# Prompt index scores and top-k moved into the cached-key stage of a two-layer hybrid decoder step

### What is the reference?

```python
def dsa_block(q, iq, iw, qpos, kidx, gather_kv, topk):      # heads A
    s = jnp.einsum('bthd,bld->bthl', iq, kidx)              # 4 index heads x 64
    score = jnp.einsum('bth,bthl->btl', iw, jax.nn.relu(s))
    score = jnp.where(admissible[None], score, NEG)
    _, idx = lax.top_k(score, topk)                         # prompt: 128, samples: 256
    valid = idx <= qpos[None, :, None]
    k_sel, v_sel = gather_kv(idx)
    logits = jnp.einsum('btjgd,btnjd->btjgn', qg, k_sel) * (HEAD_DIM ** -0.5)
    logits = jnp.where(valid[:, :, None, None, :], logits, NEG)
    p = jax.nn.softmax(logits, axis=-1)
    ...

def mlstm_scan(q, k, v, ig, lf, c0, n0, m0):                # heads C, "matrix memory"
    ...
        b = jnp.cumsum(fc, axis=1)                          # the gate sums
        logw = jnp.where(causal, b[:, :, None, :] - b[:, None, :, :] + ic[:, None, :, :], -jnp.inf)
        log_inter = b + m[:, None, :]
        mt = jnp.maximum(log_inter, jnp.max(logw, axis=2))
    ...
```

### What was edited?

The index products of the prompt, their ReLU, the weighted sum, the causal mask (GpSimd) and the top-k move from the token loop to between the 32 units of the cached-key stage. The choice is kept as a uint8 mask UNSEL instead of a float bias, and the token loop applies it in one operation per head. The transposes of the gate rows, the gate logs, their cumulative sum, the running maximum and its exponential move to the same stage. GpSimd takes over the rest part of two more weight tiles. In the token loop the head order is changed, and the gate steps are dealt out anew: per t from 32 to 46 steps before, 52 after; fewer steps in the stage of cached values and in the loop over heads. The broadcast of the samples' selection comes after the last projection and 16 gate steps.

```diff
-BY_POOL = NPROJ + NG - CUT - 2
+BY_POOL = NPROJ + NG - CUT
 STEPS = 16
-LAST, PAST_P = 16, 24
-IN_TM = [30, 36, 42, 48, 54, 60, 66, 72, 76, 80, 84, 88]
-CUM, ROWS, SEL, DOTS = 96, 104, 108, 112
-IN_R = [DOTS + 2 * (s + 1) for s in range(8)]
-LOOP = [(IN_R[-1] + 28 * v + 12, IN_R[-1] + 28 * v + 28) for v in range(8)]
-IN_T = [[10, 8, 8, 6], [10, 8, 14, 8], [10, 8, 16, 8], [10, 8, 20, 8]]
+LAST, PAST_P = 16, 32
+IN_TM = [PAST_P + 4 * (i + 1) for i in range(11)]
+SEL, DOTS = 80, 88
+IN_R = [DOTS + 3 * (s + 1) for s in range(8)]
+LOOP = [(IN_R[-1] + 24 * v + 10, IN_R[-1] + 24 * v + 24) for v in range(8)]
+IN_T = [[14, 14, 10, 14] for t in range(NT)]
...
 # TensorE
+                def index_product(n):
+
+                    t, h = divmod(n, 4)
+                    p0, w = 64 * (h % 2), 128 * (t + 1)
+                    if n >= 3:
+                        pe.wait_ge(*ix_relu.nth(l, n - 3))
+                    finish(mm(PS[:, n % 3, 0:w], F[p0:p0 + 64, IQ + h // 2, 128 * t:128 * t + 128],
+                              F[p0:p0 + 64, IKD, 0:w], start=True, stop=True), ix_done)
+
                 pe.wait_ge(*q_pad.nth(l, 0))
+                for t in range(NT):
+                    ins = nc.tensor.transpose(PS[:, 3, t * 128:(t + 1) * 128], F[:, SM, t * 128:(t + 1) * 128], ident)
+                finish(ins, sm_tm)
                 for u in range(NU):
...
                     ins.then_inc(tile_used.sem, 1)
+                    if 1 <= u <= 16:
+                        index_product(u - 1)
+                    if u == 8:
+                        pe.wait_ge(*sm_cin.nth(l, 0))
...
+                        finish(ins, sm_cum)
+                    elif u == 16:
+                        pe.wait_ge(*sm_rt.nth(l, 0))
...
+                        finish(ins, sm_tr)
+                pe.wait_ge(*ix_relu.nth(l, 15))
+                pe.wait_ge(*sm_g.nth(l, 0))
                 for c in range(CUT, NPROJ):
                     project(c)
...
-                    elif c == NPROJ - 3:
-                        pe.wait_ge(*sx_sel.nth(l, 0))
...
-                        finish(ins, sx_bc)
...
                 fill(LAST)
+                pe.wait_ge(*sx_sel.nth(l, 0))
...
+                finish(ins, sx_bc)
+                fill(PAST_P)
                 pe.wait_ge(*sa_p.nth(l, 0))
...
-                pe.wait_ge(*sm_cin.nth(l, 0))
-                pe.wait_ge(*tm_ready.nth(l, 11))
...
-                finish(ins, sm_cum)
-                fill(CUM)
-                pe.wait_ge(*sm_rt.nth(l, 0))
...
-                finish(ins, sm_tr)
-                fill(ROWS)
...
 # TensorE, token loop
-                    for h in range(4):
-                        p0 = 64 * (h % 2)
-                        if h >= 2:
-                            pe.wait_ge(*ix_relu.nth(l, 4 * t + h - 2))
-                        elif t:
-                            pe.wait_ge(*at_trc.nth(l, 4 * t - 2 + h))
-                        finish(mm(PS[:, 2 * (h % 2), 0:w], F[p0:p0 + 64, IQ + h // 2, 128 * t:128 * t + 128],
-                                  F[p0:p0 + 64, IKD, 0:w], start=True, stop=True), ix_done)
...
                     for h in range(2):
-                        pe.wait_ge(*ix_relu.nth(l, 4 * t + 2 + h))
+                        if t:
+                            pe.wait_ge(*at_trc.nth(l, 4 * t - 2 + h))
                         attend(h)
                     fill(TO_T[t][0])
+                    for h in range(2, 4):
+                        pe.wait_ge(*at_max.nth(l, 4 * t + h - 2))
+                        attend(h)
 
                     pe.wait_ge(*sp_mask.nth(l, t))
...
                     fill(TO_T[t][2])
-                    for h in range(2, 4):
-                        pe.wait_ge(*at_max.nth(l, 4 * t + h - 2))
-                        attend(h)
-                    fill(TO_T[t][3])
...
                     values(l, t, 3)
+                    fill(TO_T[t][3])
...
 # ScalarE
-                        for u in range(NU):
-                            if by_act(u):
-                                cached_keys(act, l, u)
+                        act.wait_ge(*sm_tm.nth(l, 0))
+                        do(A(SMT[:, :, 48:64], PS[:, 3, :].rearrange("p (t c) -> p t c", c=128)[:, :, 64:80], ACT.Copy),
+                           sm_tmc)
+                        for k in range(NU):
+                            if k + RING < NU and by_act(k + RING):
+                                cached_keys(act, l, k + RING)
+                            if 1 <= k <= 16:
+                                t, h = divmod(k - 1, 4)
+                                w = 128 * (t + 1)
+                                act.wait_ge(*ix_done.nth(l, k - 1))
+                                if t:
+                                    act.wait_ge(*ix_sum.nth(l, t - 1))
+                                do(A(S[:, h, 0:w], PS[:, (k - 1) % 3, 0:w], ACT.Relu), ix_relu)
+                            if k == 4:
...
+                            elif k == 18:
...
+                            elif k == 28:
...
                         split(l, CUT)
                         split(l, CUT + 1)
                         act.wait_ge(*sx_done.nth(l, 0))
+                        act.wait_ge(*ix_sum.nth(l, NT - 1))
...
 # VectorE
+                def score(t):
+
+                    return TM[:, T_CK + t, 0:t + 1, :].rearrange("p t d -> p (t d)")
+
+                def unselected(t):
+
+                    return UNSEL[:, UNSEL_AT[t]:UNSEL_AT[t] + 128 * (t + 1)]
+
+                def index_scores(t):
+
+                    w = 128 * (t + 1)
+                    dve.wait_ge(*ix_relu.nth(l, 4 * t))
+                    ts(score(t), S[:, 0, 0:w], SMT[:, t, 36:37], None, ALU.mult, ALU.bypass)
+                    for h in range(1, 4):
+                        dve.wait_ge(*ix_relu.nth(l, 4 * t + h))
+                        stt(score(t), S[:, h, 0:w], SMT[:, t, 36 + h:37 + h], score(t), ALU.mult, ALU.add,
+                            ix_sum if h == 3 else dve_own)
+
+                def select(t, between=lambda k: None):
+
+                    dve.wait_ge(*ix_mask.nth(l, t))
+                    if t == 0:
+                        ts(unselected(t), score(t), NEG / 2, None, ALU.is_le, ALU.bypass, bias_ready)
+                    else:
+                        for k in range(TOPK_P // 8):
+                            between(k)
+                            do(v_.max(M8[:, :], score(t)))
+                            do(v_.match_replace(score(t), M8[:, :], score(t), TAKEN))
+                        ts(unselected(t), score(t), TAKEN / 2, None, ALU.is_gt, ALU.bypass, bias_ready)
+
+                index_scores(0)
...
+                select(0)
+                index_scores(1)
+                dve.wait_ge(*sm_cum.nth(l, 0))
...
+                select(1)
+                index_scores(2)
+                dve.wait_ge(*sm_row.nth(l, 0))
...
+                select(2)
+                index_scores(3)
...
+                select(3, sample_index_weights)
+
                 dve.wait_ge(*sx_score.nth(l, 0))
                 for k in range(TOPK_S // 8):
...
 # VectorE, token loop
+                    def masked(h):
+
+                        dve.wait_ge(*at_qk.nth(l, 4 * t + h))
+                        stt(S[:, h, 0:w], unselected(t), NEG, PS[:, 2 * (h % 2), 0:w], ALU.mult, ALU.add)
+                        do(v_.reduce_max(MX[:, h:h + 1], S[:, h, 0:w], AX))
+                        ts(MX[:, h:h + 1], MX[:, h:h + 1], -0.125, None, ALU.mult, ALU.bypass, at_max)
+                    masked(0)
+                    masked(1)
...
+                    masked(2)
+                    masked(3)
```

More of the change, by code:

```diff
@@ L173, in trunk_kernel @@
         PST = sb("PST", [128, 386])
+        UNSEL = sb("UNSEL", [128, TRI_W], mybir.dt.uint8)
+        UNSEL_AT = [0, 128, 384, 768]
         M8 = sb("M8", [128, 8])
@@ L242, in trunk_kernel @@
         xbc_ready = sig("conv_activated", 6)
-        tm_done = sig("transposed", 12)
-        tm_ready = sig("token_major_ready", 12)
+        tm_done = sig("transposed", 11)
+        tm_ready = sig("token_major_ready", 11)
+        sm_tm = sig("gate_rows_transposed", 1)
+        sm_tmc = sig("gate_rows_copied", 1)
         sm_v = sig("gate_inputs_ready", 1)
@@ L390, in lo_ready @@
         def lo_ready(l, m):
-            if CUT + 2 <= m < NPROJ + NG:
-                return w_lo_p.nth(l, m - CUT - 2)
-            return w_lo.nth(l, m if m < CUT + 2 else m - BY_POOL)
+            if CUT <= m < NPROJ + NG:
+                return w_lo_p.nth(l, m - CUT)
+            return w_lo.nth(l, m if m < CUT else m - BY_POOL)
         def full(l, n):
@@ L421, in _ @@
         def _(sp):
-            sp.dma_start(PT[:, :], pages).then_inc(pt_loaded.sem, 16)
+            sp.dma_start(PT[0:1, :], pages).then_inc(pt_loaded.sem, 16)
             for dst, src in ((X[:, :, :], x_in), (K[:, :], consts), (V[:, :, :], vecs)):
@@ L645, in _ @@
                             partner(i)
-                pe.wait_ge(*q_pad.nth(l, 0))
+                def index_product(n):
```

(148 more changed lines are left out.)

55 lines of the change are left out of this document (12 added, 43 removed).

### What does the profiler show before the change?

How to read it: one execution, slowest core, us unless ns; L and a number is a source line. 1 busy time by engine, 2 the same in 40 slices (tenths; PEclk the granted TensorE clock), 3 DMA queues, 4 the chain that set the end, 5 groups by cost and what they waited for, 6 DMA issues and landing times. The chain is left out here.

```text
span 2826.3 us, 41242 instructions
## 1 busy us (share of the span) xinstructions
PE 2417.6 (86%) x16296; PEld 2079.1 (74%) x16296; DVE 1293.8 (46%) x2065; ACT 1018.3 (36%) x1534; POOL 300.7 (11%) x318
## 2 busy tenths in 40 slices
PE   6879769997789889999887897699878897999996
PEld 5659557675557789999885785676756576999895
DVE  3329224222666466563342473233236665666623
ACT  3123233333334345552230223333334333555521
POOL 0003111331110000000000131112312000000000
PEclk9989875998989899999999897769989898999998
DMA  4352540222116122222315435211211251222221
GB/s 152 124 190 88 157 126 30 68 74 65 34 41 196 60 68 90 91 96 81 107 53 176 146 97 177 93 34 57 82 46 53 63 171 45 90 90 90 91 83 60
DMA packets 111827, 263.99 MB, mean 93 GB/s; under 512 B 13458, under 2 KB 47250, under 8 KB 110738
## 3 DMA queue, kind: packets, MB, share of 16 engines
q1 hardware_dynamic: 99074, 238.25, 26.6%
q10 hardware_dynamic: 12560, 23.11, 2.5%
HBM read 233.71 MB, written 27.59 MB: 92 GB/s over the span
## 5 line engine op out<-in xcount | busy, mean ns | idle before, releaser
L515 PE MATMUL PS<-XH,WH 128*128 128x260 f32 x2592 | 540.5, 290 | 43.9 <-DVE XL L1360 34.4
L1036 ACT ACTIVATE WH<-R 128x1024 fp32r<-128x1024 f32 x270 | 285.9, 1059 | 720.3 <-PE PS L515 566.8
L515 PE MATMUL PS<-XL,WH 128*128 128x260 f32 x2592 | 529.0, 286 | 5.3 <-issue 5.3
L515 PE MATMUL PS<-XH,WL 128*128 128x260 f32 x2592 | 528.4, 286 | 0.0
L1384 DVE TENSOR_TENSOR WL<-R,WH 128x1024 fp32r<-128x1024 f32 x176 | 215.8, 1226 | 548.5 <-ACT WH L1036 548.1
L515 PEld LDWEIGHTS PS<-XH,WH 128*128 128x128 f32 x2592 | 408.8, 193 | 52.4 <-issue 41.9
L515 PEld LDWEIGHTS PS<-XL,WH 128*128 128x128 f32 x2592 | 406.8, 192 | 5.7 <-issue 5.7
L515 PEld LDWEIGHTS PS<-XH,WL 128*128 128x128 f32 x2592 | 406.2, 192 | 0.0
L602 PE MATMUL PS<-XH,WH 128*128 128x260 f32 x1024 | 323.3, 316 | 13.9 <-ACT RB L1054 10.1
L1760 POOL TENSOR_TENSOR WL<-R,WH 128x1024 fp32r<-128x1024 f32 x94 | 224.6, 2390 | 893.2 <-ACT WH L1036 892.7
L602 PE MATMUL PS<-XL,WH 128*128 128x260 f32 x1024 | 307.8, 301 | 0.0
(11 more groups left out here) (319 smaller groups left out, 3197.1 us busy)
## 6 DMA issues: line engine op xcount, KB each, us to landing
R<-w_up SPq DMA_DIRECT2D x88, 512.0 KB, 3.3
R<-w_gate SPq DMA_DIRECT2D x64, 512.0 KB, 3.8
R<-w_proj SPq DMA_DIRECT2D x58, 512.0 KB, 3.3
R<-w_down SPq DMA_DIRECT2D x44, 512.0 KB, 3.3
R<-k_c SPq DMA_DIRECT2D x72, 256.0 KB, 3.5
GATES<-RB SPq DMA_DIRECT2D x128, 130.0 KB, 3.8
S<-GATES SPq DMA_DIRECT2D x64, 260.0 KB, 2.7
R<-k_c ACTq DMA_DIRECT2D x56, 256.0 KB, 4.0
```

Source lines behind the costliest of these rows:

```text
L515: i = mm(PS[:, bank + a, 0:HALF], p[:, w, k * 128:(k + 1) * 128], x[:, a * HALF:(a + 1) * HALF], start=first and p is WH and x is hi, stop ...
L1036: do(A(WH[:, half(l, m), :], slot(l, SPLIT[m]), ACT.Copy), w_hi)
```

### How long did it take before?

| what | us |
|---|---|
| median of 3 runs (lowest, highest) | 2830.25 (2829.61, 2830.66) |
| profiled execution: time, span | 2827.99, 2826.3 |
| granted TensorE clock, mean over the span | 0.902 of full |
| busy: TensorE, VectorE, ScalarE, GpSimd | 2417.6, 1293.8, 1018.3, 300.7 |
| cached-key stage, layer 0 (118 to 184 us): busy TensorE, VectorE, ScalarE | 41.36, 0.34, 0.90 |
| its DMA rate and granted clock | 243 GB/s, 0.80 |
| projections after it (184 to 290 us): busy TensorE, VectorE | 99.49, 84.93 |
| cached values and transposes (320 to 400 us): busy TensorE; DMA rate | 50.71; 175 GB/s |
| token loop (680 to 850 us): busy TensorE, VectorE, ScalarE | 138.28, 98.21, 70.15 |
| one matmul of 128x256 float32 in the cached-key stage: early, late | 0.63, 0.38 |

### Did it help?

The kernel needs nearly the same time, 0.47% less.

| | before | after |
|---|---|---|
| median us (8 runs each) | 2829.93 | 2816.19 (2809.31 to 2825.08) |
| ratio, 95% interval | | 0.9953 [0.9939, 0.9967] |
| span of the profiled execution, us | 2826.3 | 2823.4 |
| granted clock over the span | 0.902 | 0.890 |
| TensorE busy, us | 2417.6 | 2465.5 |

The change is 13.7 us faster, a third of the forecast 44 us; the time lies inside the stated range of 2,752 to 2,822 us, near its slow end. The profiled execution after is the slowest of its eight.

A forecast was written before the change was run, and what follows sets the result against it. TensorE was taken to be held by hand-offs where the change acts. A gain of 37 us per layer, less 6, 5 and 4 us, left net 22 us, 44 us in two layers: 2,786 us, range 2,752 to 2,822.

The forecast's parts named there:

- the two waits of the token loop: First layer's prompt attention loop: TensorE waits 19.4 us for masked softplus, 6.8 us for masked weights; gain 20 us per layer.
- the sixteen index products: Moved from token loop to cached-key stage: 0.38 us per 256 columns, 8 us per layer; most fit in 24.1 us page waits.
- 6 us for stalls: Cached-key stage: products wait for ReLU, ReLU for the previous block's sum, so page loads stall; 6 us per layer given back.
- The wait for the gate sums: Moving the gate sums removes 6.3 us and shortens the chain to the sample products, about 3 us more.
- The wait for the sample selection: Sample top-k starts some 8 us later; its 5.4 us wait moves behind the projections and grows: 5 us given back.
- the waits for value pages: Less gate work lies under these waits: 4 us per layer given back.

### Why was the prediction wrong in size?

The forecast was 2,786 us, 44 us faster, with a range of 2,752 to 2,822; the change brought 13.7 us (2816.19 us), inside the range and less than a third of the forecast gain. The direction was right and the two waits of the token loop shrank, but the price of the moved work and the path of the last gate results were wrong.

**The main cause: the cached-key stage ran at half of TensorE's clock.** The prediction priced the sixteen index products at the faster of two rows (0.38 us for a matmul of 256 columns; the row beside it said 0.63), 8 us per layer, and let them fit in the 24 us in which TensorE waited for pages. A product is two matmuls in the trace, so the price was too low at either clock: TensorE was busy with the products for 13.2 us in layer 0 at the full clock (added alone to the kernel before) and 22.0 us in the change. In the profile of the change TensorE ran 47.8 us on end at the granted clock 0.50 in each layer, busy in 10.00 of 10 us, while the page loads fell from 243 GB/s to 135 to 181. The stage grew from 65.0 and 60.1 us to 83.3 and 82.9, where the prediction allowed 6 us for stalls. In the same execution TensorE lost 50.8 us of idle time and gained 47.9 us of busy time: the waits were removed, and most of what they gave was spent in slower matmuls.

At the half clock the stage is short of TensorE. In the trace of the change a unit of keys with a product of 256 columns took 3.0 us there (starts at 129.9, 132.9, 135.9 us), while the pages of a unit come every 2.0 us in the kernel before (65.0 us over 32 units). From waiting for loads the stage turns into keeping them waiting.

The long stretch isn't in every execution. Over three profiles of the change, six layers, the 47.8 us stretch stood in three; the spans with it were 2823.4 and 2816.7 us, against 2805.9 us for the one without. The 23 runs of the change spread over 2,807 to 2,828 us, the four slowest at a granted clock of 0.890 to 0.894, the four fastest at 0.898 to 0.903. Without the long stretch the stage still took 71.4 and 75.8 us, 22 us more than before in the two layers where 12 were allowed; with it, 41 us. By these profiles 19 us of the 41 are the long stretch in both layers, and the other 22 are products and hand-offs, 10 more than was counted.

What makes the stretch long is shown in good part. The same code with the products contracted over 128 rows instead of 64 (same columns, same hand-offs, each the sum of two heads) took 2803.15 us, all four runs below each of the 23 runs of the change. In ten profiled layers with full-width 64-row products and their hand-offs the clock fell 14 times while the products ran, and six of the falls lasted 30.7 to 47.8 us. Each of these six came within 1.6 us of a wait of 1.3 to 1.9 us for a page, and none ended before the last product. In four layers with 128 rows the clock fell seven times while the products ran, and no fall lasted over 6.8 us. The granted clock over the span was 0.901 to 0.904 in all eight runs with 128 rows. So the long stretches begin at a wait for a page, and the full-width 64-row products keep them going. The top-k isn't needed: without it one layer still had 34.1 us of half clock.

Some things stay open. The 128-row products also hold other values; a run with 64 rows of zeros beside the 64, which would keep them, was not made. The same 64-row products added to the kernel before, with no reader, left the stage at 64.4 and 58.7 us and the time 0.2% above before, but in that profile the clock never fell while they ran, so whether they alone can hold it down is not known; two of its ten runs took 2,848 and 2,852 us and have no trace. And with products of 64 columns the stage was short (72.0 and 69.7 us, no stretch over 13.7) but the kernel took 2815.03 us, since other stages became 16 us longer; what made them longer is not shown.

In the rows, busy time alone did not bring the clock back: the engine was fully busy and stayed at half until the last 64-row product was past. By the Trainium skill, TensorE: Matmul & The Clock Gate, section "What's actually happening", the slow clock is the default and activity releases it. This trace doesn't bear that out for busy time: 10.00 of 10 us busy, and a granted clock of 0.50. The duration of one matmul bears out the clock record (0.63 us for 256 columns inside, 0.38 outside). In the kernel before, layer 0 of the stage had four half-clock stretches of 3.4 us and one of 6.8 us, the last four of them within 1.8 us of a wait of 2.9 to 3.6 us for pages. The Trainium skill's TensorE: Matmul & The Clock Gate, section "HAM oscillation — how this bites in real kernels", describes such a drop driven by waits for DMA; that fits these short stretches and the moment at which the long one began, not its length.

**The second step: the branches were left out of the sum.** The change ends the token loop with 14 gate steps behind the last values. The last gate logits are then stored later and must come back from memory before the first branch can be merged: in the trace of the change ScalarE waited 4.5 us for them, TensorE 4.3 us, and the branch stage took 66.9 us instead of 60.6.

```profile
ACT L1311 <- DMA S<-GATES: 4.5, 1, 4.5
```

Putting those steps ahead of the values brought it back to 60.8 us and the kernel to 2799.93 us, 16 us below the change, of which the branch stages of two layers account for 12.5. The diff showed this, and the prediction did not follow the gate logits to their reader.

**What was right, and what was right by luck.** Taking the four ReLUs out of the softplus chain and adding gate work cut the two waits of the token loop from 26.2 to 12.3 us in layer 0, 14 us against the 20 that were counted for the whole loop. The wait for the gate sums (6.3 us) is gone. The expected stall by hand-offs exists: in an execution without the long stretch TensorE waited 8.0 us for ReLU in layer 0, against 6 forecast; it isn't seen when the half clock makes TensorE the slowest anyway. Two costs that were counted did not come. The wait for the sample selection moved behind the projections as said, but it did not grow by the 5 us that were taken off for it: it was 5.4 us and is 4.7, although the sample top-k began 32 us later (at 229.5 us, before at 197.6), not 8. And the waits for value pages, for which 4 us were taken off, were 28.9 us before and 29.4 after.

With both causes undone, products over 128 rows and gate steps early, the kernel took 2782.13 us, 47 us below the 2829.34 of before and 35 below the change. That this is close to the forecast 44 is in part luck: the cached-key stage was still 20.7 us longer in the two layers, not 12, and the 18 us of the two costs that did not come made up for it.

### What carries over to other kernels?

Before work is moved into an engine's waits, price it from rows of the same matmul form, at the clock that this stage has, and ask whether the stage still keeps up at the half clock; if not, a stage that waits for DMA can turn into one that DMA waits for. When filler work is moved, follow its results to their next reader, here through memory and back. And when the profiled run is the slowest of its kernel, profile again before its stage lengths are believed.

### What did the runs show of the hardware?

TensorE can be fully busy and stay at half clock: 47.8 us in the cached-key stage with float32 matmuls whose stationary side is 32 columns wide, and 64-row products between them. The granted clock differed between executions of one kernel (0.890, 0.896 and 0.903), with 17.5 us between two spans. With 128 rows instead of 64 the long stretches did not appear, and a product of 512 columns took the same time at the full clock: 1.12 us for its two matmuls with 128 rows (first line) and with 64 in the change without the long stretch (second line).

```profile
154.75 1.12 PE L658 MATMUL PS<-F 128*128 128x512 f32 x2
```

```profile
148.95 1.12 PE L658 MATMUL PS<-F 64*128 64x512 f32 x2
```
